# Two projections with both halves of their weights as one moving operand for nine token tiles

## The diff under test

For five token tiles of `v` (0 to 4) and four of `vg` (0 to 3) both half pieces are one moving operand of 2 x 256 columns, and the output fills a bank of 512. The other tiles stay with halves. The order for `v` is: context tiles and tiles 5 to 7 with the first half; tiles 0 to 4 whole; context tiles and tiles 5 to 7 with the second half. For `vg` it is: tiles 4 to 7 with the first half; 0 to 3 whole; 4 to 7 with the second half. A whole group reads two pieces, so it needs both to be split, and keeps both in use. ScalarE's takes, and the places of the modulation and context work on TensorE and VectorE, follow the new order.

```diff
+    BOTH = {"v": 5, "vg": 4}
+    for kind, first in (("v", 2), ("vg", 4)):
+        for hf in (0, 2, 1):
+            if kind == "v" and hf != 2:
+                GROUPS += [("vc", n, hf, first + hf) for n in range(NTC)]
+            tiles = range(BOTH[kind]) if hf == 2 else range(BOTH[kind], NT)
+            GROUPS += [(kind, n, hf, first + hf % 2) for n in tiles]
...
+    def pieces(g):
+        return (g[3], g[3] + 1) if g[0] in BOTH and g[2] == 2 else (g[3],)
+    HP_FIRST = [min(n for n, g in enumerate(GROUPS) if i in pieces(g)) for i in range(len(HP))]
+    HP_LAST = [max(n for n, g in enumerate(GROUPS) if i in pieces(g)) for i in range(len(HP))]
...
+        hpb = at(RA, "hpb", [P, 2, 2, KT, HW], F32R)
+        hpl = [hpb[:, i, 0] for i in range(2)]
+        hph = [hpb[:, i, 1] for i in range(2)]
...
+            for n in range(NTC):
+                take_vc(n, 0)
+            take_v(5, 0)
+            piece_high(3)
+            take_v(6, 0)
+            take_v(7, 0)
...
+                    if h == 2:
+                        return hTh[:, k, s], hTl[:, k, s], hpb[:, :, 1, k], hpb[:, :, 0, k]
...
-                    pe.wait_ge(hp_lo, GROUPS[g][3] + 2)
+                    pe.wait_ge(hp_lo, HP_FIRST.index(g) + 2)
...
-                if g == 20:
+                if g == GAT["v", 0, 2]:
                     mod_reduce(0)
-                if g == 22:
+                    row_columns()
+                if g == GAT["v", 1, 2]:
                     mod_reduce(1)
-                if g == 21:
-                    row_columns()
-                if g == 22:
                     ctx_keys()
...
             mod_partial(2)
+            mod_partial(3)
...
             ctx_weigh(0)
-            mod_partial(3)
             piece_low(4)
             ctx_close(0)
             ctx_weigh(1)
+            ctx_close(1)
+            piece_low(5)
             mod_partial(4)
-            ctx_close(1)
```

More of the change, by code:

```diff
@@ L71, in hybrid_block @@
     GAT = {g[0:3]: n for n, g in enumerate(GROUPS)}
-    HP_FIRST = [min(n for n, g in enumerate(GROUPS) if g[3] == i) for i in range(len(HP))]
-    HP_LAST = [max(n for n, g in enumerate(GROUPS) if g[3] == i) for i in range(len(HP))]
+    def pieces(g):
+        return (g[3], g[3] + 1) if g[0] in BOTH and g[2] == 2 else (g[3],)
+    HP_FIRST = [min(n for n, g in enumerate(GROUPS) if i in pieces(g)) for i in range(len(HP))]
+    HP_LAST = [max(n for n, g in enumerate(GROUPS) if i in pieces(g)) for i in range(len(HP))]
     def pbank(g):
@@ L87, in hybrid_block @@
     EARLY = 3
-    assert EC % ESLOT == 0 and MOD_A == 4 and MOD_B == 8 and WAVE == 6
+    assert BOTH == {"v": 5, "vg": 4} and EC % ESLOT == 0 and MOD_A == 4 and MOD_B == 8 and WAVE == 6
     es = ExitStack()
@@ L143, in hybrid_block @@
         hpr = [at(RA + i * 16 * KB, f"hpr{i}", [P, KT, HW]) for i in range(2)]
-        hpl = [at(RA + i * 16 * KB, f"hpl{i}", [P, KT, HW], F32R) for i in range(2)]
-        hph = [at(RA + i * 16 * KB + 8 * KB, f"hph{i}", [P, KT, HW], F32R) for i in range(2)]
+        hpb = at(RA, "hpb", [P, 2, 2, KT, HW], F32R)
+        hpl = [hpb[:, i, 0] for i in range(2)]
+        hph = [hpb[:, i, 1] for i in range(2)]
         ring = at(RA, "ring", [P, MSLOT, KT, W])
@@ L852, in _, with take_vc @@
             act.activation(decn[:], decn[:], ACT.Exp).then_inc(row_act, 1)
+            def take_vc(n, hf):
+                g = GAT["vc", n, hf]
+                take(g, vt[:, n, 2 * hf:2 * hf + 2, 0:P], ps[:, pbank(g), 0:HW].rearrange("p (h d) -> p h d", h=2))
             def take_v(n, hf):
[L855 to L875, removed]
@@ new lines, in take_v, with take_vg @@
+                g = GAT["v", n, hf]
+                h0, nh = (0, H) if hf == 2 else (2 * hf, 2)
+                take(g, vt[:, NTC + n, h0:h0 + nh, 0:P],
+                     ps[:, pbank(g), 0:nh * P].rearrange("p (h d) -> p h d", h=nh))
+            def take_vg(n, hf):
+                g = GAT["vg", n, hf]
+                a, w = (0, W) if hf == 2 else (hf * HW, HW)
+                take(g, vg[:, n, a:a + w], ps[:, pbank(g), 0:w], ACT.Gelu_apprx_tanh)
+            for n in range(NTC):
+                take_vc(n, 0)
@@ new lines, in _ @@
+            take_v(5, 0)
+            piece_high(3)
+            take_v(6, 0)
+            take_v(7, 0)
+            act.wait_ge(row_dve, 4)
+            act.activation(rW[:], rI[:], ACT.Exp, bias=nmend[:])
+            act.activation(cw, ci, ACT.Exp, bias=nmc[:])
+            act.activation(rE[:], rB[:], ACT.Exp, scale=-1.0, bias=floorc[0:R64, :])
+            link(act.activation(rX[:], rM[:], ACT.Exp, scale=-1.0, bias=mpc[:]))
+            act.activation(xM[0:R64, :], rM[:], ACT.Copy, scale=-1.0)
@@ L876, in _ @@
+            act.activation(xF[0:R64, :], rX[:], ACT.Copy).then_inc(row_act, 1)
+            take_v(0, 2)
+            take_v(1, 2)
+            act.wait_ge(row_dve, 5)
+            act.activation(xM[R64:P, :], tM[:], ACT.Copy)
+            act.activation(xF[R64:P, :], tX[:], ACT.Copy).then_inc(row_act, 1)
+            take_v(2, 2)
             for n in range(NTC):
@@ L878, in _ @@
                 act.activation(knc[:, n], ps[:, 4 + n, :].rearrange("p (h d) -> p h d", h=H), ACT.Copy).then_inc(ckt_c, 1)
-            for n in range(NTC + NT):
-                take_v(n, 1)
[L881 to L888, removed]
+            take_v(3, 2)
+            take_v(4, 2)
+            for n in range(NTC):
+                take_vc(n, 1)
+            piece_high(4)
+            for n in range(5, NT):
+                take_v(n, 1)
+            take_vg(4, 0)
+            take_vg(5, 0)
+            piece_high(5)
+            take_vg(6, 0)
+            take_vg(7, 0)
+            for n in range(4):
+                take_vg(n, 2)
+            take_vg(4, 1)
+            take_vg(5, 1)
+            piece_high(6)
+            take_vg(6, 1)
+            take_vg(7, 1)
             for ct in range(H):
@@ L1196, in pout @@
             def pout(g):
-                kind = GROUPS[g][0]
+                kind, _, h, _ = GROUPS[g]
+                if kind in BOTH and h == 2:
+                    return ps[:, pbank(g), :].rearrange("p (a n) -> p a n", a=2)
                 return ps[:, pbank(g), 0:TC] if kind in ("gc", "kc", "vc", "v", "vg") else ps[:, pbank(g), :]
@@ L1288, in _ @@
                     chain_back()
-                if g == 20:
+                if g == GAT["v", 0, 2]:
                     mod_reduce(0)
-                if g == 22:
+                    row_columns()
+                if g == GAT["v", 1, 2]:
                     mod_reduce(1)
-                if g == 21:
-                    row_columns()
-                if g == 22:
                     ctx_keys()
-                if g == 25:
+                if g == GAT["v", 3, 2]:
                     mod_reduce(2)
-                if g == 29:
+                if g == GAT["vc", 1, 1]:
+                    mod_reduce(3)
+                if g == GAT["v", NT - 1, 1]:
                     ctx_state(0)
-                if g == 30:
-                    mod_reduce(3)
-                if g == 33:
+                if g == GAT["vg", 5, 0]:
                     ctx_state(1)
-                if g == 36:
+                if g == GAT["vg", 1, 2]:
                     mod_reduce(4)
-                if g == 44:
+                if g == GAT["vg", 4, 1]:
                     mod_reduce(5)
-                if g == 52:
+                if g == GAT["u", 0, 1]:
                     mod_reduce(6)
-                if g == 54:
+                if g == GAT["u", 1, 1]:
                     mod_reduce(7)
@@ L1864, in _ @@
             mod_partial(5)
-            piece_low(5)
             mod_partial(6)
             for n in range(NT):
-                dve.wait_ge(pj_free, GAT["vg", n, 1] + 1)
+                dve.wait_ge(pj_free, GAT["vg", n, 2 if n < BOTH["vg"] else 1] + 1)
                 link(dve.bn_stats(bns[:, n, 0, :], vg[:, n, :]))
@@ L1872, in _ @@
                     last.then_inc(vgstat_ready, 1)
-                if n == 4:
+                if n == 5:
                     piece_low(6)
```

## The program it belongs to

```python
h = rms_norm(x, norm_mix_g[l]) * (1.0 + sc) + sh          # 1024 tokens x 1024
p = h @ w_in[l]
v = p[..., K_COL + MLSTM_W:K_COL + 2 * MLSTM_W]           # 512 columns, also for the 256 context tokens
v_pre = p[..., VG_COL:VG_COL + GMLP_W]                    # 512 columns, latent tokens only
...
v = layer_norm_plain(jax.nn.gelu(v_pre))                  # the gated MLP
```

## Baseline

| what | us |
|---|---|
| time, median of 3 runs (lowest to highest) | 1749.31 (1748.43 to 1749.66) |
| the profiled execution's own time | 1748.36 |
| its span in the trace | 1746.4 |
| TensorE matmuls busy | 1668.2 (96%) |
| VectorE busy | 1350.3 (77%) |
| ScalarE busy | 1046.7 (60%) |
| TensorE's share of the chain of work that ended last | 91% |
| TensorE's waits from 112 to 330 us of the span, in all | 1.6, all for `ygT` |
| clock granted to TensorE from 121 to 270 us | 1.00 of full speed |

### One profiled run, no edit

One profiled execution on the slowest core, in us unless ns is written; L12 is line 12 of the kernel. 1 busy time (PEld: TensorE's weight loads), 2 busy tenths in 40 slices (PEclk: granted clock), 3 DMA queues, 4 the chain that ended last, 5 costly groups with the idle time before them and its releaser, 6 DMA issues.

```text
span 1746.4 us, 22137 instructions
## 1 busy us (share of the span) xinstructions
PE 1668.2 (96%) x8353; PEld 1382.7 (79%) x8361; DVE 1350.3 (77%) x1293; ACT 1046.7 (60%) x985; POOL 146.2 (8%) x137
## 2 busy tenths in 40 slices
PE   6999999999999379999999999999999999999995
PEld 3689987879888268888888888888888888888884
DVE  4566544318864788998899889989988998898897
ACT  5252221236641247777777777777777777777775
POOL 3002200002100010110100101101101001011010
PEclk9999999999999689999999999999999999999998
DMA  9216521111232669999999999999999999999996
GB/s 346 66 40 192 172 96 49 49 49 50 87 133 101 225 230 377 382 371 398 375 381 390 372 385 389 370 392 384 370 398 374 381 391 370 386 389 369 393 382 237
DMA packets 204441, 492.83 MB, mean 282 GB/s; under 512 B 5716, under 2 KB 18808, under 8 KB 204392
## 3 DMA queue, kind: packets, MB, share of 16 engines
q1 hardware_dynamic: 187616, 435.30, 66.9%
q0 software_dynamic: 13248, 47.09, 8.8%
q10 hardware_dynamic: 3528, 9.75, 1.4%
HBM read 471.07 MB, written 21.05 MB: 282 GB/s over the span
## 4 chain that ended last, share of the span: by engine, by line
PE 91%; DVE 5%; DMA 2%; ACT 1%; issue 0%; ACTq 0%; DVEq 0%; POOL 0%; POOLq 0%
PE ps L1124 88%; PE ps L1571 2%; DMA moda<-in_w_mod 1%; PE ps L1522 1%; DVE topi L2099 1%; DVE topv L2098 1%; DVE affT L2101 1%; DVE ring L2182 1%; PE ps L1459 0%; DVE wl L2149 0%; DMA xe<-ffn_in,idx_e 0%; PE ps L1143 0%; DVE wol L1981 0%; DVE ygT L1893 0%; DVE raw L1891 0%
## 5 line engine op out<-in xcount | busy, mean ns | idle before, releaser
L2149 DVE TENSOR_TENSOR wl<-ring,wh 128x2048 fp32r<-128x2048 f32 x384 | 877.4, 2289 | 104.8 <-ACT wh L1068 104.4
L1068 ACT ACTIVATE wh<-ring 128x2048 fp32r<-128x2048 f32 x384 | 737.1, 1921 | 279.4 <-PE ps L1124 279.4
L1124 PE MATMUL ps<-wh,xeh 128*128 128x512 f32 x1024 | 403.9, 394 | 0.3 <-DVE xel L2129 0.3
L1124 PE MATMUL ps<-wh,xel 128*128 128x512 f32 x1024 | 400.8, 391 | 0.0
L1124 PE MATMUL ps<-wl,xeh 128*128 128x512 f32 x1024 | 276.6, 392 | 0.0
L1124 PEld LDWEIGHTS ps<-wl,xeh 128*128 128x128 f32 x1024 | 192.4, 188 | 41.6
L1124 PEld LDWEIGHTS ps<-wh,xel 128*128 128x128 f32 x1024 | 192.5, 188 | 41.4
L1124 PEld LDWEIGHTS ps<-wh,xeh 128*128 128x128 f32 x1024 | 192.2, 188 | 40.7 <-DVE xel L2129 0.8
L1124 PE MATMUL ps<-wh,hidh 128*128 128x512 f32 x512 | 202.7, 396 | 0.0
L1124 PE MATMUL ps<-wh,hidl 128*128 128x512 f32 x512 | 200.1, 391 | 0.0
L1124 PE MATMUL ps<-wl,hidh 128*128 128x512 f32 x512 | 138.3, 392 | 0.0
(11 more groups left out here) (373 smaller groups left out, 2044.1 us busy)
## 6 DMA issues: line engine op xcount, KB each, us to landing
ring<-in_w_gate_e SPq DMA_DIRECT2D x64, 2048.0 KB, 9.2
ring<-in_w_up_e SPq DMA_DIRECT2D x64, 2048.0 KB, 9.0
ring<-in_w_down_e SPq DMA_DIRECT2D x64, 2048.0 KB, 10.5
mbw<-in_w_mod POOLq DMA_DIRECT2D x32, 512.0 KB, 5.1
hpr<-in_w_in SPq DMA_DIRECT2D x12, 1024.0 KB, 5.3
moda<-in_w_mod SPq DMA_DIRECT2D x3, 2048.0 KB, 20.2
xs<-in_x POOLq DMA_DIRECT2D x8, 512.0 KB, 8.4
wor<-in_w_out SPq DMA_DIRECT2D x2, 2048.0 KB, 7.7
```

Of the source, the lines that this page charges most:

```text
L1068: act.activation(whv[m % 4], eview(m), ACT.Copy).then_inc(hi_done, 1)
L1124: return pe.matmul(o, l, r, start=start, stop=stop)
L2149: dve.tensor_tensor(wlv[m % 4], eview(m), whv[m % 4].bitcast(F32), ALU.subtract).then_inc(lo_done, 1)
```

## On the chip

New time over old: 1.0054, so slower.

The changed kernel takes 1758.32 us, median of 6 runs (1757.71 to 1759.43), against 1749.5 us for the kernel before, median of 6 (1748.43 to 1749.89). The ratio is 1.0054, with a 95% interval of 1.0045 to 1.0064: 8.8 us slower. The profiled execution took 1758.03 us with a span of 1756.1 us (before: 1748.36 and 1746.4).

What follows compares the result with a forecast made beforehand. The prediction took TensorE as the bound from 112 to 330 us; a wait of 7.5 us less a gain of 2.9 us gave +4.6 us, 0.26% slower: 1754.0 us, range 1750.8 to 1757.0.

Steps and rivals of the forecast that it cites:

- The bound: TensorE in the groups of v and vg: it is the bound, so gains or losses there reach the end almost one for one.
- The gain: TensorE's v and vg groups: a whole tile in place of two halves saves 0.32 us, nine tiles 2.9 us.
- The size of the wait: TensorE before the first whole tile of v: it stands about 7.5 us for the low part of piece 3.
- The clock: TensorE after the wait: a lower clock, outside the sum; this or a late piece 6 would add one to three us.
- the upper side: Slower end of the range, to 1757.0 us: a lower clock after the wait or late piece 6 adds one to three us.
- The later pieces: Weight pieces after piece 3 come in time: piece 4 has some 7 us to spare, piece 5 some 2.7, piece 6 about 1.

## Looking back

### Why the prediction was right in its direction and wrong in its size

The kernel became 8.8 us slower (1749.5 to 1758.3 us), and the main cause is a new wait of TensorE. The first whole tile of `v` needs weight piece 3 (the second half of the columns of `v`) split, some 18 us earlier than any group needed it before; but on VectorE the low part of that piece still stands behind the second modulation step. TensorE stood for 8.7 us, and came back at a granted clock of 0.50, so that the tile behind the wait took 7.49 us in place of 5.56. With that single VectorE instruction moved ahead of the modulation step the changed kernel took 1747.4 us beside 1748.9 us for the kernel before; with that early wait alone added to the kernel before, it took 1759.9 us.

- **The bound.** Forecast: TensorE is the bound there, and what it loses reaches the end one for one. Right: the early wait for piece 3 put into the kernel before held TensorE for 8.6 us, the slow matmuls behind it cost 2.1 us, and that kernel became 11.0 us slower.
- **The gain.** Forecast: 0.32 us for each whole tile, 2.9 us for nine, from 5.44 us in place of 2 x 2.88 us. Right in size as far as the rows go: two whole `vg` tiles stood 5.43 us apart. With the low part moved up the stretch with the nine tiles was 1.8 us shorter than before although it held 0.9 us of another wait, and the kernel 1.5 us faster (0.2 to 3.5 by the interval).
- **The size of the wait.** Forecast 7.5 us; 8.85 us passed between the time when the first whole tile could have started and its start, so that this term was 1.35 us short. The forecast took the end of the low part from one profile of the kernel before. There VectorE had waited 1.49 us for the last weights of its first modulation step; in the profile of the changed kernel it waited 2.68 us. The change alone did not decide this: in the kernel before with only the early wait added, the same weights came late as well (2.86 us), and in the changed kernel with the low part moved up they came early (1.52 us). Why they come at one time or the other wasn't settled.
- **The clock: the step that failed.** The sum was "7.5 - 2.9 = +4.6 us", with the clock behind the wait at nothing and no reason given. A lower clock stood only beside it, on the upper side, where it and a late piece 6 were to add "one to three us". It belonged in the sum: TensorE's clock went from 1.00 to 0.50 while the engine stood and stayed there some 4 us into the new work, so that the first whole tile took 7.49 us in place of 5.56, 1.9 us more. The half tile behind the early wait put into the kernel before lost 2.1 us in the same way. With the wait filled by matmuls that nobody reads, the tile took 5.67 us at a clock of 1.00 and the time was 1755.6 us. The Trainium skill, "TensorE: Matmul & The Clock Gate", section "What's actually happening", has the same two levels, 1.2 and 2.4 GHz, set by how busy the engine has been; the traces here agree, with 0.50 and 1.00 of full speed.
- **The later pieces.** Forecast: piece 6, the first of `u`, has "about 1 us" to spare. It came 0.7 us late: its load took 8.8 us beside two loads of modulation weights, and not the 5.3 us that are the median of the piece loads, so that ScalarE waited 1.58 us for it. Without that wait the 0.9 us left over would have been about what was forecast.

The profile before had shown what a long wait does to the clock. TensorE waits 35.9 us there for the choice of tokens, and the kernel puts 28 matmuls that nobody reads right behind that wait. TensorE in order of time, and two stretches:

```profile
619.12 0.48 PE L1510 MATMUL ps<-ident,topf 64*128 64x64 f32 x2 [35.86 <-DVEq L2108]
619.53 8.05 PE L1124 MATMUL ps<-wh 128*128 128x512 f32 x28
```

```profile
615.00:620.00 5.00, 0.88 (x3) 0.76 (x4) 4.09 (x14) 0.00 (x0) 0.00 (x0) 0.50 0.00 0
620.00:625.00 5.00, 5.00 (x18) 3.95 (x18) 4.63 (x8) 0.00 (x0) 2.97 (x2) 0.75 0.00 0
```

TensorE comes back at a granted clock of 0.50, and the mean from 620 to 625 us is 0.75.

With 8.85 for the wait, 1.9 for the clock, 0.7 for piece 6, all measured, less the forecast 2.9 for nine whole tiles, the sum is 8.6 us; the trace shows 8.59 us from the first whole tile's place to `u`, and the kernel became 8.8 us slower. The 2.6 us of the clock and piece 6 are what the forecast had allowed for on the upper side; for the wait's further 1.35 us it had no term.

### What to carry to other kernels

When a group is reordered so that it needs an operand earlier, follow that operand back through the order of every engine that makes it. Here ScalarE's part was moved along, and one instruction on VectorE was not, which turned a gain of about 1.5 us into a loss of 8.8. A new wait of TensorE as long as this one is priced with the matmuls that come after it at the lower clock, about 2 us here on top of 8.7, and not by its length alone; the 0.54 us wait for piece 6 left the granted clock at 1.00 from 250 to 275 us. The time of a load is taken from a load with the same neighbours: loads of the same size took 5.3 us in the median and 7.8 and 8.8 us beside two others, which is more than a margin of 1 us covers.

### What the runs showed of the hardware that had not been expected

A moving operand of two blocks of 256 columns, 16 KB apart in each partition, went at the pace of one block of 512: 5.43 against 5.44 us for 24 matmuls. Each matmul costs about 13 ns on top of its columns. 24 of 256 columns take 2.88 us, 120 ns each, and 24 of 512 take 5.44 us, 226.7 ns each. So 256 more columns cost 106.7 ns, which is one column for each cycle at 2.4 GHz, and 13.3 ns are left over at either width. The Trainium skill, "TensorE: Matmul & The Clock Gate", section "Back-to-back issue gap", states about 2.5 ns above the columns for an isolated matmul at the full clock, and says itself that streams with weight loads in between differ; by its 2.5 ns the nine tiles would have saved 0.5 us, an estimate. The rows here, with a weight load before each matmul, show 13 ns, and the measurement decides.
